# Attention weights in four half loads, feed-forward blocks loaded one at a time, and four feed-forward steps placed earlier, in a one-launch hybrid decoder layer

### What is the reference?

```
h = LN(alpha*h + 0.5 * (silu(h @ Wg) * (h @ Wu)) @ Wout)          # feed-forward 1
q, f, i, g, v = split(h @ w_mix_in)                               # 4 x 512 columns and 512 pooling columns
forget = lb + (1-lb)*sigmoid(f); key = 1 - forget                 # gated linear recurrence (4 heads of 128)
o = scan(q, key, i, log forget); o = rmsnorm(o) * silu(g)
p = causal multi-scale mean pooling of v, then a map per group
h = LN(alpha*h + concat(o, p) @ w_mix_out)                        # mixer
h = LN(alpha*h + softmax(h Wq (mem Wk)^T / 16) (mem Wv) Wo)       # cross-attention, 4 heads, 256 memory tokens
h = LN(alpha*h + 0.5 * (silu(h @ Wg2) * (h @ Wu2)) @ Wout2)       # feed-forward 2
```

### Which lines change?

1. `att_load_pool` issues four DMAs of 1 MB in place of two of 2 MB: the first half of K2 when the last f projection is done, the first half of V2 after the last i projection, the second half of K2 after the last q projection, the second half of V2 after the last g projection. Their users wait for both halves (32 in place of 16).
2. The first four w_in blocks of feed-forward 2 are no more planned one behind the other between K2 and V2. They stand apart in GpSimd's stream: block 0 just before the root of LN g29, block 1 before the cast of g34, block 2 before the root of LN g30, block 3 before the gate of tile 15.
3. Steps 0 to 3 of feed-forward 2 use blocks 0 to 3 on the first 512 tokens, steps 4 to 7 the same blocks on the other 512 tokens. Steps 0 to 3 are planned early: step 0 between the two output chains of mixer tile 15, steps 1 and 2 after the scores of attention tile 9, step 3 after the first scores chain of tile 10. The products go to other slots of H (`hslot`): blocks 0 to 3 to slots 8 to 11, blocks 4 to 11 to slots 0 to 7. The refill of a buffer waits for the last step that reads it (`last_use`).
4. The tables of planned times have new numbers, and so the streams have another order at some places. On TensorE the scores of tile i come ahead of the first attention or output chain beside them. On SP the transpose of mixer tile 15 comes ahead of the load for g38 where it came behind it. On GpSimd the root of LN g26 comes ahead of the second half of V2 where it came behind V2. The pieces of w_out follow later: the last one, piece 21, stands behind the refill after step 39, where it stood behind that after step 31.

```diff
-PACE = dict(lead=16.844, win=59.939, tile0=59.842, ltile=23.86, a1=9.972, atile1=10.84, atile2=10.905, f2=17.557, step2=4.522)
+PACE = dict(lead=16.844, win=59.927, tile0=59.656, ltile=23.86, a1=9.972, atile1=10.84, atile2=9.464, f2=34.164, step2=4.098)
+FX = (-38.334, -19.782, -19.824, -12.787)
+WI2 = (-84.046, -68.868, -63.043, -53.054)
-HT2 = 44 * STEP2 + 16 * YT
+HT2 = 40 * STEP2 + 16 * YT
+KV = 3.568
...
-    return F2 + HT2 + STEP * s if half else F2 + STEP2 * s
+    if half:
+        return F2 + HT2 + STEP * s
+    return F2 + FX[s] if s < 4 else F2 + STEP2 * (s - 4)
...
-def step(s):
+def step(f, half, s):
+    if (f, half) == (1, 0) and s < 8:
+        return s % 4, s // 4
     return 2 * (s // 4) + s % 2, s // 2 % 2
+def hslot(f, j):
+    if f == 0 or j >= 12:
+        return j
+    return j + 8 if j < 4 else j - 4
+def last_use(f, half, j):
+    return max(s for s in range(44) if step(f, half, s)[0] == j)
...
-                    if s in (0, 2):
+                    if s in (0, 4 if (f, half) == (1, 0) else 2):
...
-                    yield (-100.0, -98.0, -81.5, -79.5)[ld] if f == 0 else t_w(3) + 50.0 + ld
+                    yield (-100.0, -98.0, -81.5, -79.5)[ld] if f == 0 else F2 + WI2[ld]
...
-                    s1 = 4 * (pj // 2) + 2 + pj % 2
+                    s1 = last_use(f, ph, pj)
...
-            for to, src, name, kinds in ((K2, k2_d, "k2", "fq"), (V2, v2_d, "v2", "ig")):
-                yield t_w(3) + max(max(PROJ_AT[kind]) for kind in kinds) + 2.0
-                for kind in kinds:
-                    for k in range(4):
-                        e.wait_ge(full((kind, 3, k)), after((kind, 3, k)))
-                e.dma_start(out=to.rearrange("p k n -> p (k n)"), in_=src).then_inc(sem(name), 16)
+            for kind, to, src, name, part in (("f", K2, k2_d, "k2", 0), ("i", V2, v2_d, "v2", 0), ("q", K2, k2_d, "k2", 1),
+                                              ("g", V2, v2_d, "v2", 1)):
+                yield t_w(3) + max(PROJ_AT[kind]) + KV
+                for k in range(4):
+                    e.wait_ge(full((kind, 3, k)), after((kind, 3, k)))
+                rows = slice(4 * part, 4 * part + 4)
+                e.dma_start(out=to[:, rows, :].rearrange("p k n -> p (k n)"),
+                            in_=src[:, part * 4096:(part + 1) * 4096]).then_inc(sem(name), 16)
```

More of the change, by code:

```diff
@@ L50 @@
 STEP2 = PACE["step2"]
-HT2 = 44 * STEP2 + 16 * YT
-MIX = dict(sc=-2.319, mask=-1.008, pm=3.053, add=3.764, mul=0.258, sb=16.072, o=4.913, osq=5.991, ostd=6.368, osg=3.236,
-           on=11.051, on_tr=9.527, pool=-0.628, pool_xt=3.406, out=20.918)
-ATT = dict(exp=4.19, rec=5.925, norm=9.889, et=8.827, out=19.607)
+HT2 = 40 * STEP2 + 16 * YT
+MIX = dict(sc=-3.688, mask=-1.008, pm=1.775, add=3.666, mul=0.982, sb=7.196, o=4.872, osq=6.569, ostd=6.688, osg=2.552,
+           on=11.24, on_tr=9.096, pool=0.22, pool_xt=3.804, out=20.918)
+ATT = dict(exp=5.517, rec=5.714, norm=9.692, et=9.226, out=19.857)
+KV = 3.568
 PB = dict(sc=2, pm=3, o=4, pool=5, as1=0, as2=4)
-LN = dict(mom=0.285, var=1.375, std=1.7, cen=3.372, nrm=6.551, nb=8.918, store=8.363, tr=12.825)
+LN = dict(mom=0.285, var=1.827, std=1.7, cen=3.588, nrm=6.78, nb=8.565, store=8.235, tr=11.686)
 def t_ffn(f, half, s):
@@ L101, in t_x @@
     return F1 + 0.9 + 1.4 * (tt - 4) if tt < 8 else F1 + 105.0 + 7.0 * (tt - 8)
-def step(s):
+def step(f, half, s):
+    if (f, half) == (1, 0) and s < 8:
+        return s % 4, s // 4
     return 2 * (s // 4) + s % 2, s // 2 % 2
-PROJ_AT = dict(f=(-0.294, 10.21, 8.556, 8.8), i=(13.258, 20.427, 23.291, 20.439), q=(33.161, 32.484, 34.033, 34.408),
-               g=(26.265, 43.04, 48.709, 53.6), v=(45.417, 49.686, 38.949, 52.981))
+def hslot(f, j):
[4 more added lines that the diff above has]
+    return max(s for s in range(44) if step(f, half, s)[0] == j)
+PROJ_AT = dict(f=(0.922, 8.689, 8.227, 7.889), i=(13.675, 22.59, 23.323, 20.219), q=(33.534, 31.608, 34.035, 34.056),
+               g=(25.598, 43.601, 44.871, 53.435), v=(45.622, 47.826, 42.212, 53.869))
 PROJ = sorted([(kind, j, off) for kind, offs in PROJ_AT.items() for j, off in enumerate(offs)], key=lambda t: t[2])
-MIXW = dict(tanh=2.283, log=15.306, log_h=-3.609, cum=16.472, cum_h=0.151, exp=22.41, exp_h=1.446, nexp=22.057, kd=19.87,
-            kd_h=2.366, gl=17.492, g=27.955, kt=26.186, kt_h=4.508, qd=-0.714)
+MIXW = dict(tanh=2.283, log=12.566, log_h=-2.629, cum=16.346, cum_h=0.151, exp=22.126, exp_h=1.446, nexp=22.057, kd=19.87,
+            kd_h=4.419, gl=17.547, g=25.861, kt=24.626, kt_h=12.333, qd=-0.33)
 T_Q = [off for kind, j, off in PROJ if kind == "q"]
@@ L606, in ffn_a_pe @@
                 for s in range(44):
-                    j, tg = step(s)
+                    j, tg = step(f, half, s)
                     ld = half * JC + j
@@ L688, in ffn_out_pe @@
                     bank_free(e, key)
-                    mm_chain(e, ps(key), [(H[:, j, t0:t0 + 128], wo[:, j, nh * 512:(nh + 1) * 512]) for j in range(JC)]).then_inc(
+                    mm_chain(e, ps(key), [(H[:, hslot(f, j), t0:t0 + 128], wo[:, j, nh * 512:(nh + 1) * 512]) for j in range(JC)]).then_inc(
                         full(key), 1)
```

6 lines of the change are left out of this document (3 added, 3 removed).

### What does the profiler show before the change?

One profiled execution on the slowest core, in us unless ns is written; L12 is line 12 of the kernel. 1 busy time (PEld: TensorE's weight loads), 2 busy tenths in 40 slices (PEclk: granted clock), 3 DMA queues, 4 the chain that ended last, 5 costly groups with the idle time before them and its releaser, 6 DMA issues.

```text
span 1385.6 us, 20428 instructions; the slowest of 8 cores (1358.2 to 1385.6 us)
## 1 busy us (share of the span) xinstructions
PE 1286.0 (93%) x6382; PEld 607.7 (44%) x6508; DVE 644.4 (47%) x911; ACT 321.8 (23%) x729; POOL 240.9 (17%) x436
## 2 busy tenths in 40 slices
PE   5999999999999999999972888999989999999996
PEld 4444445554444444444431433444434444444442
DVE  1321145511112655879852898666433552111354
ACT  2112211123221014644520443233111001111000
POOL 2522100101000001223231242222210000000000
PEclk9999999999999999999986999999999999999998
DMA  8899876676857747344399789899995226353031
GB/s 160 126 170 168 141 145 160 147 127 119 142 123 151 172 91 192 77 119 107 91 204 143 160 180 232 189 165 155 143 210 94 79 76 151 62 92 61 16 107 61
DMA packets 134070, 183.93 MB, mean 133 GB/s; under 512 B 89936, under 2 KB 94032, under 8 KB 131664
## 3 DMA queue, kind: packets, MB, share of 16 engines
q0 software_dynamic: 25200, 88.16, 38.0%
q1 hardware_dynamic: 108480, 93.42, 27.9%
q10 hardware_dynamic: 288, 1.05, 0.3%
HBM read 199.30 MB, written 39.39 MB: 172 GB/s over the span
## 4 chain that ended last, share of the span: by engine, by line
PE 83%; DMA 7%; DVE 4%; issue 4%; ACT 2%; DVEq 0%; SPq 0%; ACTq 0%; POOLq 0%; POOL 0%
PE ps L400 82%; DMA arena<-arena 4%; DMA arena<-wf_in 3%; DVE arena L479 1%; ACT arena L1368 1%; DVE arena L496 1%; PE ps L408 1%; DVE arena L523 0%; ACT arena L1038 0%; DMA resid<-arena 0%; DVE arena L527 0%; DVE arena L1345 0%; DVE arena L1066 0%; PE ps L1141 0%; DVE arena L1100 0%
## 5 line engine op out<-in xcount | busy, mean ns | idle before, releaser
L400 PE MATMUL ps<-arena 128*128 128x512 bf16 (+2 forms) x5922 | 1265.1, 372 | 75.5 <-DMA arena<-arena 44.5
L400 PEld LDWEIGHTS ps<-arena 128*128 128x128 bf16 x6048 | 583.1, 98 | 739.4 <-issue 89.0
L676 DVE SCALAR_TENSOR_TENSOR arena<-arena,ps 128x512 bf16<-128x512 f32 x176 | 120.9, 687 | 386.4 <-PE ps L400 379.4
L479 DVE SCALAR_TENSOR_TENSOR arena<-arena,ps 128x512 f32<-128x512 f32 x128 | 87.5, 683 | 143.2 <-PE ps L400 143.0
L652 ACT ACTIVATE arena<-ps 128x512 f32<-128x512 f32 x132 | 78.7, 596 | 276.2 <-PE ps L400 276.2
L708 POOL DMA_DIRECT2D arena<-wf_in x88 | 48.1, 547 | 473.1 <-PE ps L400 463.1
L523 DVE SCALAR_TENSOR_TENSOR arena<-arena 128x1024 f32<-128x1024 f32 x64 | 85.1, 1329 | 54.4 <-POOL arena L511 54.1
L496 DVE BATCH_NORM_STATS2 arena<-arena 128x6 f32<-128x512 f32 x128 | 88.8, 694 | 20.5 <-DVE arena L479 19.9
L509 POOL TENSOR_SCALAR arena<-arena 128x1 f32<-128x1 f32 x64 | 16.0, 251 | 422.7 <-DVE arena L502 422.5
L527 DVE SCALAR_TENSOR_TENSOR arena<-arena 128x1024 f32<-128x1024 f32 x64 | 81.5, 1274 | 1.6 <-DVE arena L523 0.7
L657 ACT ACTIVATE arena<-ps 128x512 f32<-128x512 f32 x44 | 26.3, 597 | 138.9 <-PE ps L400 138.9
(11 more groups left out here) (108 smaller groups left out, 446.7 us busy)
## 6 DMA issues: line engine op xcount, KB each, us to landing
arena<-wf_in POOLq DMA_DIRECT2D x88, 512.0 KB, 6.5
resid<-arena SPq DMA_DIRECT2D x48, 512.0 KB, 4.6
arena<-resid SPq DMA_DIRECT2D x48, 512.0 KB, 4.7
arena<-wf_out POOLq DMA_DIRECT2D x44, 256.0 KB, 11.2
out<-arena SPq DMA_DIRECT2D x16, 512.0 KB, 2.6
arena<-x SPq DMA_DIRECT2D x14, 512.0 KB, 4.5
arena<-lngb POOLq DMA_DIRECT2D x10, 512.0 KB, 12.3
arena<-wmi POOLq DMA_DIRECT2D x4, 1024.0 KB, 18.8
```

The costliest lines, as they stand in the source:

```text
L400: ins = e.matmul(out, l, r, start=(i == 0), stop=(i == n - 1))
L479: e.scalar_tensor_tensor(zt[n % 4][:, cs], zt[n % 4][:, cs], ALPHA, ps(key), ALU.mult, ALU.add).then_inc(free(key), 1)
L676: e.scalar_tensor_tensor(H[:, j, tg * TG:(tg + 1) * TG], sg[n % 2], factor, ps(uk), ALU.mult, ALU.mult).then_inc(free(uk), 1)
```

### How fast was the old version?

| | |
|---|---|
| median of three runs | 1394.09 us |
| the profiled execution | 1387.42 us |
| its slowest core's span (core 2) | 1385.6 us |
| spans of cores 0 to 7 | 1375.9, 1359.4, 1385.6, 1381.0, 1372.7, 1358.2, 1359.0, 1361.7 us |
| core 2: TensorE, VectorE, ScalarE, GpSimd busy | 1286.0, 644.4, 321.8, 240.9 us |

### What did the forecast say?

TensorE does nearly all the work, idling mainly from 700 to 900 behind transposes delayed by loads. Terms take 41.2 us off core 2 (1385.6 to 1344); 4 for the slowest core and 1.8 around it give 1350 us, range 1334 to 1376.

### What happened to the run time?

The kernel now needs 2.6% less time.

The changed kernel takes **1353.59 us**, the median of four runs (1350.36 to 1354.36), where the kernel before took 1394.58, the median of four runs that now include the three shown above. The ratio is 0.9742, with a 95% interval of 0.9695 to 0.9789: 41 us less, where 1350 was forecast. Timed again in a later session, it took 1357.4 where the kernel before took 1387.3: 30 us less, a ratio of 0.9783 with an interval of 0.9736 to 0.9829. The profiled execution took 1350.36 us. Some executions run with the cores of one die at a lower granted clock and take longer; the medians, means and ratios in this document leave them out.

The account below looks back on a forecast made before the run.

Parts of the forecast that it names:

- Tile 10: Mixer tile 10's transpose lands after 5.3 us, its wait falls from 8.7 to 1.7: 9.3 us gained with clock.
- Tile 11: Mixer tile 11's transpose no longer makes TensorE wait: 25.4 us gained on core 2, nothing on core 5.
- The wait at tile 12: Root of LN g26 issued ahead of V2's last load on GpSimd: 2.5 of 3.7 us go, on all cores.
- Attention tile 1: Scores of tile 13 put ahead of this tile's scores give cover: 0.5 of 2.4 us gained.
- Tile 15: Transpose put ahead of the load on SP no longer waits for a store: 3 us gained, 0 to 5.5.
- The blocks: Four w_in blocks, moved among later mixer and attention tiles, delay transposes: 4 us lost, ends 0 and 39.
- rival (a): w_in blocks collide with attention-stage transposes, 16 to 24 us lost in place of 4: about 1366 us, chance 0.17.
- The early steps: Steps 0 to 3 of feed-forward 2, planned early, fill only small gaps: 1.5 us gained, ends 0 and 8.
- The late w_in wait: Core 2 waits 6.0 us for w_in behind piled w_out pieces; slower sequence thins them: 3 us gained there alone.
- (c): Rival: a load's mere presence, not the number queued, delays transposes, so both waits stay: 1390 us, chance 0.09.
- (d): Rival, slower: the jam forms again at the blocks in the attention stage: 1402 us, chance 0.05.
- (b): Rival: early steps and new order fill nearly all gaps, 6 us more, and 4 from blocks: 1339 us, chance 0.11.

Follow-up runs that it names:

- both_loads: The kernel before with both load changes, w_in blocks apart and K2 and V2 in halves, no early steps, old order elsewhere: 1369.3 us, ratio 0.9853.
- after_again: The changed kernel itself, run again in the third session beside the kernel before: 1357.4 us, ratio 0.9783.
- experiment 3: The changed kernel with K2 and V2 as whole 2 MB loads by the old loop, 1365.0 us; with those two loads planned 1.6 us later, 1361.9 us.
- wi_apart: The kernel before with only the four w_in blocks spread to the change's planned times, K2 and V2 whole: 1373.2 us, ratio 0.9883.
- kv_whole: The changed kernel with K2 and V2 again as two whole 2 MB loads by the old loop: 1365.0 us, ratio 0.9845.
- wi_pile: The changed kernel with the four w_in blocks put back at their old planned times: 1365.1 us, ratio 0.9834.
- wi_later: The changed kernel with w_in blocks 1 to 3 moved 22 to 25 us later in the order: 1361.1 us, ratio 0.9840.

### Why was the prediction right, and where it missed?

The mean of the cores lets the gain be walked in order: 1371.7 before, 1360.6 with the blocks apart (11 less), 1354.4 with halves too (6 less), 1349.2 to 1350.9 with the new planned order (4 to 5 less), 1343.9 to 1346.3 with the early steps (about 5 less). From the third on the kernels compared ran on different chips, so these steps are good to a few us only. In all they make 25 to 28 us. Some 5 to 10 more come from the spread: before, the slowest core stood 16 to 20 us above the mean, now 10 to 11, which is the prediction's "both come to the same number". The rest of the 41 is how the runs fell: the first comparison had the kernel before at 1394.6, the three later sessions at 1387 to 1392, and the changed kernel's second set of runs 30 us below it. That 1350 was met within 4 us is in part luck: the sum takes 37 us off an execution of 1387.4, and its end was taken for the median, which had to fall by 44.

The split between the parts was wrong. The sum gave all but 4.5 us to the two load changes; both_loads has 22 of the 41. The order and the early steps brought the rest.

**Tile 10.** The landing of 5.3 taken for it is the upper end of seven cores (2.7 to 5.3; 2.7 to 5.9 on all eight of after_again), so core 2 got all of its 8.7 us back and the slow matmuls behind them. Core 1 missed both marks: its transpose took 10.0 with K2's half no nearer than elsewhere, its gap is 6.2, and the clock fell there.

```profile
716.73 8.41 PE L419 MATMUL ps<-arena 128*128 128x512 bf16 x32 [6.20 <-DMA arena<-arena]
```

That TensorE's clock would not fall between 700 and 760 held on cores 2, 3 and 4 alone; the other five have a mean granted clock of 0.94 to 0.97 there, and in after_again seven cores have 1.00. On core 7, too, 32 matmuls took 8.75 us behind a gap of only 1.46, where 7.07 are usual. The idle time from 700 to 870, forecast at 12 to 18 us, is 16.7 on core 2 and 18.7 to 23.6 on the others.

**Tile 11** went as predicted: 2.4 us and no gap, on core 2 with V2's half 1.2 us behind. Here the argument was right for one reason more than it gave. It counted how much is loaded; that V2 stays behind the transpose counts as well (experiment 3). The kernel before had V2 behind it, too, with four blocks not yet landed, and took 5.0 to 28.5, so that place alone isn't enough.

**The wait at tile 12** fell from 3.67 to 1.5 to 1.7, so 2.0 to 2.2 of the predicted 2.5. **Attention tile 1** gained its 0.5 (1.97 for 2.44). **Tile 15**: on core 2 the wait fell from 5.48 to 2.79, so 2.7 went where 3 was taken. In both_loads core 2 still waits 5.5 there and the others 4.6 to 8.3, so it is the new order that shortened it. Core 2 of the changed kernel:

```profile
802.79 1.89 PE L419 MATMUL ps<-arena 128*128 128x512 bf16 x8 [2.79 <-DMA arena<-arena]
```

**The blocks.** 4 us was predicted, 3.0 to 4.8 measured in the mean. The size was right and the picture too even: not 1 us at each block, but one or two gaps of 4 to 9 us somewhere on each core. The 1 us came from an uneven pair: the 4.0 to 5.6 of the earlier trace rows are transposes of a layer norm, 128x1024, of which the quickest in the kernel before took 3.0, and the 2.4 is one of 128x512. On core 1 of after_again the window of the blocks holds 15 us less work, so rival (a), 16 to 24, is nearly what a single core can meet.

**The early steps and the order** were under-sized. The sum had 1.5 for the steps (2 to 5 by the best estimate) and nothing for the reordered mixer stage, where from 440 to 640 the mean idle time fell from 5.7 to 3.9.

**The late w_in wait** is the term that failed. The slower sequence was to thin the pile, for 3 us gained on core 2. On core 2 it is longer instead, 9.1 us for 6.0:

```profile
PE ps L419 <- DMA arena<-wf_in: 9.1, 3, 6.1
```

Core 2's GpSimd, by the first of these waits:

```profile
939.13 0.53 POOL L727 DMA_DIRECT2D arena<-wf_in  x1
939.65 1.07 POOL L739 DMA_DIRECT2D arena<-wf_out  x2
949.02 0.54 POOL L727 DMA_DIRECT2D arena<-wf_in  x1 [8.30 <-PE ps L419]
952.48 0.53 POOL L727 DMA_DIRECT2D arena<-wf_in  x1 [2.92 <-PE ps L419]
953.00 1.07 POOL L739 DMA_DIRECT2D arena<-wf_out  x2
```

A block still goes out with two pieces of w_out at its heels, and the next two blocks follow 3.5 us apart, the second with two pieces again. The slower sequence left this place as crowded as it was. The wait is also no property of core 2: the other seven cores have none of it, before as after, and in after_again core 2 has none and core 6 has 7.8. It falls on one core of eight in each of these three profiles, so a gain there could not be counted on. Core 2 came to 1347.9 where its sum had 1344, 6 us lost by this term and some gained at tile 10; core 5 came to 1348.4. No wait for w_out came up ahead of the first output chain, as taken.

**The rivals.** (c), that the presence of a load decides and not the number queued, falls as it was put: in wi_apart V2's 2 MB were issued 0.8 us behind the transpose of tile 11, as in the kernel before, and seven cores show 2.4 where before had 5.0 to 28.5. Only the w_in blocks ahead differ. But a part of it holds: in kv_whole one load of 2 MB, with no block near it and K2 landed 10 us or more before, is enough for 12.3 to 14.0 us when it is issued just ahead. The prediction's own account, that the amount queued sets the delay, lacks this. The Trainium skill, DMA: Bandwidth & Descriptors, section Queues, rings and completion order, has each DMA engine take turns between its queue rows packet by packet. By that rule, the loads queued behind the one that is being moved should cost a transpose nothing more. The landings of 16.1 to 18.2 in wi_pile and of up to 28.5 in the kernel before, against 14.0 at most beside one load, speak against it, and the 5.0 to 8.7 on four cores of the kernel before do not; no run here changes the number of loads alone. (d) falls: even wi_later, with two blocks 3.5 us apart, loses some 5 to 8 us and stays far below before. (b), 1339, falls as well: the mean of the cores of the changed kernel is 1343.9 to 1346.3, and its slowest core 1353.6 to 1357.4.

**What is open.** Why the length of a jam differs so between cores that run the same order: 5.0 to 28.5 at tile 11 before, and 19.9 on core 7 of wi_pile at tile 10 where six of its cores have 2.7 to 5.1 with the same loads at the same distance. The traces don't show whose packets stand ahead.

### What carries over to other kernels?

When one engine's queue issues large loads and another's issues small DMAs on which TensorE waits, look at the order of their issues in time, not at the mean bandwidth. Spread the large ones so that the one before has landed, and put each just behind the small one, not just ahead of it: that place alone was worth 10 us of landing, though at most some 3 us of time, as other transposes paid. Splitting the large loads gave, in the mean of the cores, 3 us with the pile in place and 6 with the blocks apart, and about 2.6 of each come from the root that the new loop moved. So what the size itself gave was about nothing with the pile in place and some 4 us with the blocks apart. And of the time that the slowest core loses in a jam, some is the luck of that core: of the 41 us gained here 25 to 28 were in the mean of the cores.

### What was not expected of the hardware?

- A 2 MB read issued 0.1 to 0.4 us ahead of a 128x512 transpose made it land after 12.3 to 14.0 us on eight cores; issued 1.5 us behind, after 2.4 to 4.0. Alone such a transpose takes 2.4.
- A transpose's issue itself grows when reads are queued ahead: 1.2 to 1.7 us as a rule on the SP queue, 6.9 us on core 7 of the changed kernel (at 787.6, landing after 11.1), 12.2 on core 3 of wi_later. What stands behind it on SP waits as long, so one jam reaches several tiles.
- Two blocks of 1 MB 3.5 us apart cost a gap of 6 to 11 us on six of eight cores; single ones 8 to 15 us apart cost up to 9, and some 4 in the mean for all four.
- On core 7 of the changed kernel the granted clock was 0.83 from 710 to 720, with idle gaps of 0.86 and 1.46 us just before, and 32 matmuls took 8.75 us where 7.07 are usual: 1.7 us more. Core 6, with 1.35 us for the second gap, shows the same 8.75; core 2, with the gap of 0.86 alone, shows 7.07 and 1.00.
- Two blocks issued 0.9 us behind a transpose cost it some 5 to 8 us of landing when 2 MB had gone out 4.7 us ahead of it (10.3 to 14.7 against 5.2 to 6.6), and next to nothing on six of eight cores when it was 1 MB.
